# Experts in pairs: split gather and scatter, eight weight stages, paired subtractions

## What was changed

Two experts form a pair of 132 blocks. One gather makes the 256 columns of both, from hs split into hs_hi and hs_lo, in two phases; one scatter adds both results, each split into ye_hi and ye_lo after it was multiplied by its gate. The selection matrix is no longer multiplied by the gates; sixteen small matmuls bring the gates to the slots. The expert stage has eight stages in place of six, the ring twelve slots; a subtraction covers two blocks. On TensorE the loop over experts is written out. The final norm's weights are loaded after the last sum.

```diff
-SLOTS = 11
+SLOTS = 12
 STAGES = 6
+STAGES_E = 8
...
+def pair():
+    even, odd = swiglu("expert", 0), swiglu("expert", 1)
+    return even[:-4] + odd[:4] + even[-4:] + odd[4:]
...
 # TensorE: gather
-for t in range(TT):
-    mm = nc.tensor.matmul(bk[:, x * P:(x + 1) * P], hs[:, t, ch * P:(ch + 1) * P],
-                          sel[:, bass.ds(e * 256 + t * P, P)], start=(t == 0), stop=(t == 1))
+for t in range(TT):
+    for part in (hs_hi, hs_lo):
+        mm = nc.tensor.matmul(bk[:, x * 256:(x + 1) * 256], part[:, t, ch * P:(ch + 1) * P],
+                              sel[:, bass.ds(p * 512 + t * 256, 256)], ...)
...
 # TensorE: scatter
-mm = nc.tensor.matmul(bk, sc_cur[:, t * P:(t + 1) * P], ye[:, 512 * n:512 * n + 512],
-                      start=True, stop=True)
+for d in range(2):
+    for part in (ye_hi, ye_lo):
+        mm = nc.tensor.matmul(bk, sc_cur[:, d, t * P:(t + 1) * P], part[:, d, 512 * n:512 * n + 512], ...)
...
 # TensorE: order
+def pair(p, last):
+    for d in range(2):
+        for step in range(1, NJ):
+            gate_up(p, d, step)
+            if step >= 2:
+                down(p, d, step - 2)
+            turn(p, d, step - 1)
+        if d == 0:
+            gate_up(p, 1, 0)
+        elif not last:
+            gather(p + 1, 0)
+        turn(p, d, NJ - 1)
+        down(p, d, NJ - 2)
+        if d and not last:
+            gather(p + 1, 1)
+        down(p, d, NJ - 1)
+    if not last:
+        gate_up(p + 1, 0, 0)
+    scatter(p)
...
+bk = claim("gates", r)
+for e in range(NE):
+    for t in range(TT):
+        o = e // 2 * 512 + t * 256 + e % 2 * P
+        mm = nc.tensor.matmul(bk[:, e:e + 1], sel[:, o:o + P].bitcast(F32), rt[:, 8, 8 * t + e:8 * t + e + 1],
+                              start=(t == 0), stop=(t == 1))
...
-with pe.Fori(0, NE - 1) as e:
-    expert(e, False)
-expert(NE - 1, True)
+for p in range(NP - 1):
+    pair(p, False)
+pair(NP - 1, True)
...
 # VectorE
+def lo_pair(n, i):
+    s0, st = n % SLOTS, i % STAGES_E
+    v.tensor_tensor(w_lo[:, st:st + 2, :], ring[:, s0:s0 + 2, :], w_hi[:, st:st + 2, :].bitcast(F32),
+                    ALU.subtract).then_inc(s["lo_ready"], 1)
...
+for t in range(TT):
+    dve.wait_ge(s["hs_hi_ready"], t + 1)
+    v.tensor_tensor(hs_lo[:, t, :], hs[:, t, :], hs_hi[:, t, :].bitcast(F32), ALU.subtract).then_inc(s["hs_lo_ready"], 1)
...
+def result(p, dn):
+    v.scalar_tensor_tensor(out=ye_lo[:, d, 512 * n_:512 * n_ + 512], in0=bank(("ey", r, d, n_)),
+                           scalar=gate_now[:, d:d + 1], in1=ye_hi[:, d, 512 * n_:512 * n_ + 512].bitcast(F32),
+                           op0=ALU.mult, op1=ALU.subtract).then_inc(s["ye_lo_ready"], 1)
```

More of the change, by code:

```diff
@@ L62 @@
 _at = 0
-for _name, _w in (("ident", 128), ("half", 128), ("tri_ge", 128), ("ones", 128), ("tri_lt", 128), ("iota", 128),
-                  ("group_mask", 128), ("neg_mask", 384), ("mask_bias", 384), ("decay", RH * 256),
+for _name, _w in (("neg_mask", 384), ("mask_bias", 384), ("decay", RH * 256), ("tri_ge", 128), ("half", 128), ("ident", 128),
+                  ("ones", 128), ("tri_lt", 128), ("iota", 128), ("group_mask", 128),
                   ("rope_cos", 128), ("rope_sin", 128), ("first_key", 8)):
@@ L68 @@
 CONST_W = _at
-CONST_A = CONST["half"][1]
+FIRST = slice(CONST["half"][0], CONST["ident"][1])
 ROW = {}
@@ L124, in full, with swiglu @@
         jobs.extend([(name, l, cb, kq) for kq in range(4)])
-    def swiglu(name):
+    def swiglu(name, *which):
         out = []
@@ L129, in swiglu @@
             if step < NJ:
-                out += [(name + "_gu", step, kq) for kq in range(4)]
+                out += [(name + "_gu", *which, step, kq) for kq in range(4)]
             if step >= 2:
-                out += [(name + "_down", step - 2, k) for k in range(2)]
+                out += [(name + "_down", *which, step - 2, k) for k in range(2)]
         return out
+    def pair():
+        even, odd = swiglu("expert", 0), swiglu("expert", 1)
+        return even[:-4] + odd[:4] + even[-4:] + odd[4:]
     for l in range(DEPTH):
@@ L143, in plan_jobs @@
             jobs += swiglu("dense")
-    return jobs, swiglu("expert")
+    return jobs, pair()
 def plan_banks():
@@ L244, in plan_banks, with pair @@
                 use((0, 1, 4, 5)[i], "scT", 0, i)
+            use(2, "gates", 0)
     before = list(count)
[L247 to L256, removed]
+    def pair(r):
+        for ph in range(2):
+            for i in range(2):
+                use(6 + i, "xg", r, ph, i)
+        for d in range(2):
+            for step in range(NJ):
+                use(2 + (step + d) % 2, "egu", r, d, step)
+                use(4 + (step + d) % 2, "ehT", r, d, step)
+            for n in range(2):
+                use(n, "ey", r, d, n)
@@ L257, in expert @@
         for i in range(4):
             use((0, 1, 4, 5)[i], "eo", r, i)
-    expert(0)
-    per_expert = [count[b] - before[b] for b in range(8)]
+    pair(0)
+    per_pair = [count[b] - before[b] for b in range(8)]
     for b in range(8):
-        count[b] = before[b] + NE * per_expert[b]
+        count[b] = before[b] + NP * per_pair[b]
     for i in range(4):
         use((0, 1, 4, 5)[i], "scT", 1, i)
-    expert(1)
-    return uses, per_expert
-def swiglu_order(engine):
-    _, blocks = plan_jobs()
[L276 to L289, removed]
-    return items
@@ L293, in expert_order @@
[L293 to L300, removed]
-    return items
-SCALAR_DENSE, VECTOR_DENSE = swiglu_order("scalar"), swiglu_order("vector")
@@ L305, with row_items, dense_order @@
-SCALAR_EXPERT, VECTOR_EXPERT = expert_order("scalar"), expert_order("vector")
+    use(2, "gates", 1)
+    pair(1)
+    return uses, per_pair
+def row_items(engine, j, gu, turned):
+    if engine == "scalar":
+        return [(gu - 0.5, "silu", j), (turned - (1.3 if j[-1] == NJ - 2 else 0.4), "hidden", j)]
+    return [(gu + 0.5, "gated", j), (turned - 0.6 if j[-1] == NJ - 2 else turned + 0.5, "hidden", j)]
+def dense_order(engine):
+    blocks = [k for k in plan_jobs()[0] if k[0].startswith("dense")]
+    no = {(k[0][6:], *k[1:]): n for n, k in enumerate(blocks)}
+    items = [(float(i), "block", i) for i in range(len(blocks))]
+    for j in range(NJ):
+        turn = no["down", j - 1, 1] if 1 <= j < NJ - 1 else no["gu", 1, 3] if j == 0 else no["down", NJ - 3, 1]
+        items += row_items(engine, (j,), no["gu", j, 3] + LAG, turn + LAG)
+    return items
@@ new lines, in pair_order @@
+def pair_order(engine):
+    _, blocks = plan_jobs()
+    no = {(k[0][7:], *k[1:]): n for n, k in enumerate(blocks)}
+    items = [(float(i), "block", i) for i in range(JOBS_P)] if engine == "scalar" else \
+        [(2 * i + 1.0, "block", i) for i in range(JOBS_P // 2)]
+    for d in range(2):
+        for j in range(NJ):
+            turn = no["down", d, j - 1, 1] if 1 <= j < NJ - 1 else no["gu", d, 1, 3] if j == 0 else \
+                no["gu", 1, 0, 3] if d == 0 else no["down", d, NJ - 3, 1]
+            items += row_items(engine, (d, j), no["gu", d, j, 3] + LAG, turn + LAG)
+        out = no["down", d, NJ - 1, 1] + 1 + LAG
+        items += [(out - (1.5 - 0.1 * n if engine == "scalar" else 1.2 - 0.1 * n), "result", (d, n)) for n in range(2)]
+    if engine == "scalar":
+        items += [(20.5, "scatter_matrix", ()), (JOBS_P - 0.8, "gathered", (0,)), (JOBS_P + 0.9, "gathered", (1,))]
+    else:
+        items += [(JOBS_P - 0.6, "gathered", (0,)), (JOBS_P + 1.1, "gathered", (1,))]
+        items += [(JOBS_P + LAG + 2.6 + 0.1 * (i % 2) + i // 2, "scattered", (i,)) for i in range(4)]
+    return items
@@ L531, in stage_release @@
             for k in blocks:
[L532 to L535, removed]
+                if k[0].endswith("_gu") and k[-1] == 3:
+                    out.append(fill_gu(*k[1:-1]))
+                elif k[0].endswith("_down") and k[-2:] == (NJ - 1, 1):
+                    out.append(fill_down(*k[1:-2]))
                 else:
@@ L603, in experts, with body @@
             items = schedule(order)
-            def body(e, first, last):
+            def body(p, first, last):
                 mine = [(at, what, j, 0) for at, what, j in items
[L607 to L611, removed]
+                        if at < JOBS_P and not (first and what == "block" and j < ahead) and not (last and what == "gathered")]
+                before = [(at - JOBS_P, what, j, -1) for at, what, j in items if at >= JOBS_P and not first]
+                for _, what, j, d in sorted(mine + before, key=lambda x: x[0]):
+                    do[what](p + d, j)
                 if last:
                     for at, what, j in items:
-                        if at >= JOBS_E:
-                            do[what](e, j)
+                        if at >= JOBS_P and what != "gathered":
+                            do[what](p, j)
             body(0, True, False)
-            with eng.Fori(1, NE - 1) as e:
-                body(e, False, False)
-            body(NE - 1, False, True)
```

(205 more changed lines are left out.)

186 lines of the change are left out of this document (84 added, 102 removed).

## What the kernel has to compute

```python
def swiglu(x, w_gu, w_down):
    gate, up = jnp.split(x @ w_gu, 2, axis=-1)
    return (jax.nn.silu(gate) * up) @ w_down

def moe_swiglu(x, w_router, w_gu, w_down):
    logits = (t @ w_router).astype(F32)
    top_logits, top_idx = lax.top_k(logits, TOP_K)
    top_w = jax.nn.softmax(top_logits, axis=-1)
    gates = jnp.sum(jax.nn.one_hot(top_idx, N_EXPERTS, dtype=F32) * top_w[..., None], axis=1)
    for e in range(N_EXPERTS):
        out = out + gates[:, e:e + 1].astype(t.dtype) * swiglu(t, w_gu[e], w_down[e])
```

## The kernel as it stood

| what | value |
|---|---|
| time, median of 3 | 1675.89 us |
| the profiled execution: time, span | 1674.72 us, 1672.8 us |
| PE busy | 1580.8 us (94%) |
| PEld (weight loads) busy | 1227.2 us (73%) |
| DVE busy | 1131.7 us (68%) |
| ACT busy | 852.2 us (51%) |
| DMA | 384.20 MB, mean 230 GB/s |

### Profiler output for the unedited kernel

The page is one execution under the profiler, slowest core; times in us unless marked ns, Lnnn a source line. Parts: engine busy times, 40 slices in busy tenths (PEclk is TensorE's granted clock), DMA queues, the critical chain, the costliest instruction groups (busy, mean ns, idle before and its releaser), DMA issues.

```text
span 1672.8 us, 22969 instructions
## 1 busy us (share of the span) xinstructions
PE 1580.8 (94%) x6945; PEld 1227.2 (73%) x6945; DVE 1131.7 (68%) x1534; ACT 852.2 (51%) x1180; POOL 56.3 (3%) x70
## 2 busy tenths in 40 slices
PE   7999997899997989997879999999999999999995
PEld 6667556688886657657768788787887878788784
DVE  5936133656544923133379999998989989999995
ACT  4223224444442112224257777776777767777774
POOL 0000000075000000000000000000000000000000
PEclk9987999899998997999789999999999999999998
DMA  8421442466651421342259999999999999999992
GB/s 286 158 76 51 150 155 77 133 202 184 193 173 58 158 94 50 126 151 89 88 178 366 315 364 370 313 366 319 366 359 325 373 307 366 318 365 370 326 366 103
DMA packets 288253, 384.20 MB, mean 230 GB/s; under 512 B 25499, under 2 KB 231067, under 8 KB 288027
## 3 DMA queue, kind: packets, MB, share of 16 engines
q1 hardware_dynamic: 283430, 381.87, 68.3%
q10 hardware_dynamic: 4724, 1.23, 0.3%
HBM read 381.98 MB, written 1.05 MB: 229 GB/s over the span
## 4 chain that ended last, share of the span: by engine, by line
PE 91%; ACT 3%; DVE 3%; issue 1%; SPq 1%; DMA 0%; ACTq 0%; DVEq 0%
PE ps L745 20%; PE ps L747 20%; PE ps L746 19%; PE ps L768 8%; PE ps L782 7%; PE ps L800 3%; PE ps L1161 2%; PE ps L1211 2%; PE ps L1200 1%; PE ps L1047 1%; PE ps L926 1%; PE ps L916 1%; PE ps L945 1%; PE ps L1030 1%; DVE w_lo L2105 1%
## 5 line engine op out<-in xcount | busy, mean ns | idle before, releaser
L2105 DVE TENSOR_TENSOR w_lo<-ring,w_hi 128x1024 fp32r<-128x1024 f32 x528 | 626.4, 1221 | 68.0 <-ACT w_hi L1542 68.0
L1542 ACT CAST w_hi<-ring 128x1024 fp32r<-128x1024 f32 x528 | 519.7, 1048 | 11.6 <-PE ps L747 11.4
L745 PE MATMUL ps<-w_hi,x_hi 128*128 128x512 f32 x944 | 380.5, 403 | 3.0 <-issue 1.5
L747 PE MATMUL ps<-w_lo,x_hi 128*128 128x512 f32 x944 | 369.8, 392 | 0.0
L746 PE MATMUL ps<-w_hi,x_lo 128*128 128x512 f32 x880 | 343.9, 391 | 0.0
L745 PEld LDWEIGHTS ps<-w_hi,x_hi 128*128 128x128 f32 x944 | 178.6, 189 | 41.5 <-issue 5.7
L747 PEld LDWEIGHTS ps<-w_lo,x_hi 128*128 128x128 f32 x944 | 178.0, 189 | 38.0
L746 PEld LDWEIGHTS ps<-w_hi,x_lo 128*128 128x128 f32 x880 | 166.0, 189 | 33.7 <-issue 1.7
L745 PE MATMUL ps<-w_hi,h_hi 128*128 128x512 f32 x440 | 173.8, 395 | 4.9 <-DVE h_lo L2098 4.9
L747 PE MATMUL ps<-w_lo,h_hi 128*128 128x512 f32 x440 | 173.1, 393 | 0.0
L746 PE MATMUL ps<-w_hi,h_lo 128*128 128x512 f32 x440 | 172.1, 391 | 0.0
(11 more groups left out here) (267 smaller groups left out, 1812.0 us busy)
## 6 DMA issues: line engine op xcount, KB each, us to landing
ring<-in_w_expert_gu SPq DMA_DIRECT2D x704, 256.0 KB, 6.2
ring<-in_w_expert_down SPq DMA_DIRECT2D x176, 512.0 KB, 7.7
ring<-in_w_in SPq DMA_DIRECT2D x44, 512.0 KB, 5.5
ring<-in_w_dense_gu SPq DMA_DIRECT2D x88, 256.0 KB, 3.2
ring<-in_w_cross_kv SPq DMA_DIRECT2D x32, 512.0 KB, 3.7
ring<-in_w_dense_down SPq DMA_DIRECT2D x22, 512.0 KB, 4.7
ring<-in_w_out SPq DMA_DIRECT2D x16, 512.0 KB, 6.2
ring<-in_w_cross_q SPq DMA_DIRECT2D x16, 512.0 KB, 3.5
```

The source lines that it names most:

```text
L745: nc.tensor.matmul(dst, x, w, start=first, stop=False, skip_group_check=True)
L747: return nc.tensor.matmul(dst, x, w_rest, start=False, stop=last, skip_group_check=True)
L1542: nc.scalar.copy(w_hi[:, i % STAGES, :], slot_of(BASE + i)).then_inc(s["hi_ready"], 1)
L2105: v.tensor_tensor(w_lo[:, i % STAGES, :], slot_of(BASE + i), w_hi[:, i % STAGES, :].bitcast(F32), ALU.subtract).then_inc(s["lo_ready"], 1)
```

## Measured

Change in run time: +7.4%.

With the change the kernel takes 1800.38 us (median of four runs, 1785.69 to 1806.12) against 1674.74 us for the kernel before (1673.2 to 1676.22): ratio 1.0741, 95% interval 1.0715 to 1.0768. It is slower by some 126 us.

A forecast was written before the change was run, and what follows sets the result against it. The prediction took TensorE to bound the expert stage; gathers -15, scatters -12.6, stall -2.5 and added path work +6 summed to -24 us, giving 1652 us, range 1641 to 1668.

The forecast's parts named there:

- the joined subtraction: Low-part subtraction of weight blocks, 1.22 us a block: shorter per block for two together, off the path, only leaving DVE room.
- Gather and scatter: Expert pairs: gather 3.7 us where two experts paid 7.1, scatter 3.7 where 6.9; in all -15 and -12.6 us.
- The stall at the boundaries: TensorE's stall of 0.65 us per expert: deeper staging and half the gathers may remove half, 2.5 us.
- The prediction's strongest rival: Pair boundaries: split-product work delays low parts, TensorE starves; 9 us new stall at each of four, 1688 us; slower 0.10.
- The start: Before the first pair: waiting for the low part of hs and sixteen small gate matmuls adds about 4 us.
- The tail: At the end: the low part of the result and the later load of final weights add about 2 us.
- Loop and transfers: TensorE's expert loop and DMA: unrolling should bring nothing; DMA at 346 GB/s is near but doesn't set the pace.

## Review

### Why the prediction was wrong

The forecast was 1652 us, 24 us less than before; 1800.38 was measured. The main cause of the loss is the pairing of the low-part subtractions (w_lo) against a lead of four blocks, which is how far ScalarE's and VectorE's programs run ahead of TensorE. TensorE has to wait in each step of an expert for the cast and the double subtraction of a block whose cast stands behind silu in ScalarE's program. It is shown from three sides: with silu and what follows it placed one block later and the pairing kept, the kernel took 1680.28 us; with the pairing alone undone, 1668.09; with the pairing alone added to the kernel before, 1813.67 against 1673.91.

- **The step that failed: the joined subtraction is "off the path, and pays only by leaving DVE room".** The prediction weighed VectorE's load alone and put nothing on the path for the joining. What counts is when TensorE gets the first block of the two. Let g be the last gate block of a step: ScalarE's program has silu after the cast of g+3, the third block after it, and waits there until TensorE has finished g. Before, g+3 was subtracted as soon as it was cast, and TensorE had three blocks in hand during that wait; after, g+3 had to wait for the cast of g+4 behind silu, and TensorE had two. A step went from 8.42 to about 9.73 us; 88 steps at 1.31 make 115 us, beside 126 lost in all.
- **The gain of the wide operation is small.** A subtraction of one block took 1221 ns and of two 2288, so joining saves 154 ns for two blocks. The Trainium skill, "VectorE: DVE Perf Modes", section on the TRN2 errata, gives (N + 151) / 0.96 ns for an fp32 tensor_tensor add; worked out as an estimate that is 1224 for 1024 elements and 2291 for 2048, and the trace agrees for the subtraction with 1221 and 2288. For 154 ns the first block came 1.07 us later by the subtraction alone, and later still by the wait for the second block's cast.
- **Order within an engine.** In the kernel after, silu waits 250.6 us in all for TensorE, and the casts behind it wait for nothing else (0.0 us idle before them). In the kernel before silu waited 125.7 us (the line below), with the pairing undone 128.1, with the pairing and silu one block later 128.8, and with the pairing alone added to the kernel before 236.7. The Trainium skill, "TensorE: Matmul & The Clock Gate", in its section on the array's architectural detail, calls the queues of ScalarE and VectorE strict FIFO; the chain of silu, cast and subtraction agrees.
- **Gather and scatter were sized right.** Sixteen split products of 256 columns took 1.90 us, 0.119 each where 0.115 was estimated, and 2.17 after a wait; a pair's scatter took 3.64 us where 3.7 was estimated. Only the first gather was longer: 7.42 us (3.78 and 3.64) where the forecast's sum leaves about 5, at a granted clock of 0.52 from 840 to 860 us and 0.83 from 860 to 880.
- **The stall at the boundaries was mis-sized.** The stall of 0.65 us per expert was to fall to half. It rose: some 9 us per pair in the kernel after, 8 of them new, 4.7 with the pairing undone, and 8.3 with the pairing kept and silu one block later. The chains show x_lo, ye_lo and the subtractions of weights one after the other on VectorE just when TensorE is due to go on. The prediction's strongest rival, 9 us of new stall at each of four boundaries, was close in size, but it explains 24 us of the 126; what cost most was inside the steps, where neither the sum nor a rival had looked.
- **The start was mis-sized: 4 us forecast, about 9.5 found.** From the end of the last router matmul to the third block of split products the kernel after takes 24.8 us (848.09 to 872.93); the kernel before took 15.4 (843.89 to 859.24). The first two blocks run from 867.82 on in the kernel after, and then TensorE is idle for 1.47 us, until x_lo and a double subtraction are done.
- **The tail was sized right:** 2 us were forecast, 2.1 found. In the kernel after, ye_lo adds two operations ahead of the last scatter, and the load of the final weights takes 3.78 us behind it, of which the final norm's own steps hide part. From ScalarE's first work on the last result to the end are 21.3 us after (1783.03 to 1804.3) and 19.2 before (1653.60 to 1672.8).
- **Loop and transfers.** The writing out of the loop cost nothing that the runs show: it stayed in the kernel with the pairing undone, which took 1668.09 us. DMA fell from 346 to 312 GB/s because less was asked of it; with the pairing kept and silu one block later it moved 367.

Silu in the kernel before, from its page:

```profile
L1531 ACT ACTIVATE zone_s<-ps 128x256 f32<-128x256 f32 x88 | 33.9, 385 | 125.7 <-PE ps L747 125.7
```

The start of the kernel before, from its chain of waits and then from its list of TensorE's work:

```profile
843.45 0.44 PE ps L1147 x2
```

```profile
859.24 0.39 PE L745 MATMUL ps<-w_hi,x_hi 128*128 128x512 f32 x1
```

The chain of the kernel after at its start shows where the 9.5 us went:

```profile
847.65 0.44 PE ps L1165 x2
...
848.85 2.27 DVE hs_lo L2136 x2
...
851.31 2.37 DVE sel L2147 x2
...
853.73 3.78 PE ps L1185 x16
857.51 2.58 PE ps L1282 x16
860.09 4.31 PE ps L1288 x32
864.40 3.64 PE ps L1185 x16
...
869.33 1.26 DVE x_lo L2180 x3
870.59 2.21 DVE w_lo L1668
...
872.93 0.47 PE ps L763
```

The low part of hs (2.27 us), the transposes of the selection (2.58) and the gate matmuls (4.31) stand one after the other between the router and the second gather phase, and both phases ran at the lower clock told above. The kernel before made its transposes while other engines prepared the tokens (1.91 us from 852.99).

In sum: a pair's 22 steps cost 28.8 us more, its gather and scatter 6.5 us less, and a pair was measured 30.2 us longer (230.7 against 200.5), which leaves 8 us of new stall at the boundary. For the whole stage an estimate from these figures is 115 of steps, less 26 of gather and scatter, and 24 of stall at three boundaries; with 7 from the first gather to the third block and 2 at the tail it makes 122. From the start of the first gather to the end of the span 950.6 us were measured (1804.3 - 853.73) against 825.6 (1672.8 - 847.17), 125 more; some 3 us of that have no place in the sum. The spans of these two profiled executions lie 131.5 us apart, the medians 126.

### What to carry to other kernels

Before two operations of a pipeline are joined, count the lead in blocks at the moment when the consumer lets go of a wait: joining moves the first block's arrival to the second one's, and where a producer's program holds a wait for the consumer between the two, the whole chain of producer and joined operation falls onto the consumer's path. A busy share of 91% does not say that an engine has room or lacks it; write down, from the in-order programs, which block is ready when each wait ends. If pairs are wanted, place the waits at pair borders: silu one block later did that and brought the step back to 8.42 us. Even so the kernel with pairs took 1680.28 us, 12 us more than the one without them (1668.09), so in no run here did the pairing gain time.

One thing was not run. In both kernels TensorE waits for a block's low part before the first of its three products, though two of them, x_hi w_hi and x_lo w_hi, need only w_hi. The block for which TensorE waits from the end of a step's transpose on had been cast before silu; whether a wait placed before the third product alone would hide the loss is open.

### What the runs showed of the hardware that was not expected

After the waits at two of the three pair boundaries TensorE's clock fell. The first fence has a stretch of the kernel after at each boundary (the granted clock stands before the last two columns), the second two products of its chain at the first boundary.

```profile
1100.00:1105.00 5.00, 4.38 (x12) 3.51 (x13) 2.67 (x2) 0.00 (x0) 0.00 (x0) 0.66 0.58 172
...
1330.00:1335.00 5.00, 3.01 (x13) 2.55 (x14) 4.05 (x2) 0.01 (x1) 0.00 (x0) 1.00 0.47 161
1560.00:1565.00 5.00, 3.04 (x8) 2.43 (x9) 4.01 (x2) 0.00 (x0) 0.00 (x0) 0.72 0.46 146
```

```profile
1102.40 0.43 PE ps L765
1102.83 0.43 PE ps L763
```

At the first boundary TensorE had run its second gather phase until 1090.88, and it was busy 6.57 of the 10 us up to 1100. Then eight products of 512 columns took 0.42 or 0.43 us in place of 0.23, the lower of the two levels, which costs 8 x 0.2, about 1.6 us. At the second boundary the clock stayed full after waits of the same length (1.77, 1.56 and 2.46 us against 1.77, 1.56 and 2.48). From second gather phase to second gather phase the pair with the fall took 231.4 us (1088.71 to 1320.09) and the next one, without, 230.0 (1320.09 to 1550.06). So a stall can cost more than its own length; why the clock fell at the first and third boundary and not at the second the runs don't show.
